# Value products of neighbourhood attention one item later, a ring of eight for the exponentials, and another place for the output weights

## The chip, the cores and the metric

The kernel runs on the 8 cores of one Trainium2 chip. Each core computes one sequence of the batch; nothing is exchanged between cores. The metric is the device time of the slowest core in microseconds (us), as the median of several runs.

## The reference

One encoder block for a sequence of 4096 tokens with 1024 channels. What matters here:

```python
h = rms_norm(x, norm1_g)
proj = h @ w_in                      # qa ka va | qn kn vn | ga gn
y_a = dilated_group_attention(...)   # three groups, merged by their denominators
# neighbourhood attention: 8 heads of 64 on a grid of 64 x 64 tokens;
# each query sees 8 rows x 16 columns of keys
s = einsum(q, k) * hd ** -0.5 + rpb[row offset, column offset]
s = where(column in window, s, -inf)
y_b = einsum(softmax(s), v)
x = x + (sigmoid(ga) * (y_a @ w_a) + sigmoid(gn) * (y_b @ w_b)) @ w_out
x = x + expert_choice_ffn(rms_norm(x, norm2_g))   # 16 experts, 512 tokens each
```

## The kernel before

The program is one block with an instruction list for each engine, in stages: A and B (norm and the combined projection), C (dilated attention), D (neighbourhood attention), E (branch and output projections, second norm, router logits), F (selection of the tokens of each expert), G (experts). In each stage every engine has its own function (`D_pe`, `D_act`, `D_dve`, `D_pool`, `D_sp`), whose order is written out by hand; semaphores tie them together. PE is TensorE, ACT ScalarE, DVE VectorE, POOL GpSimd.

**Stage D** has 128 items G: 4 pairs of heads (hp) x 8 strips of key rows (i) x 4 groups of 16 key columns (m, the fastest). An item covers 128 keys (8 rows x 16 columns) and all queries that can see them: up to 15 rows x 31 columns = 465, for two heads, 930 columns in all. For m = 0 it is 24 columns wide, for m = 3 it is 23. The work of one item:

- `D_pe` (L1157): two matmuls of scores, keys on the partitions, into PSUM `spn[G % 2]`. They wait until the exponential of item G-2 has been read out (`d_exp`).
- `D_act` (L1180): one exponential of the scores into `ptn[G % 7]` (`d_exp`).
- `D_dve` (L1205): a multiplication in place by the exponential of the bias table `Ep` (`d_mul`); two instructions for i = 0 and 7. The tables also hold the zeros of the window.
- `D_pe` again, through `D_pv` (L1137): value products into `yb` and denominators (products with ones) into `db`, both in PSUM. The queries of one item fall into two **blocks** of 8 query rows. So the products of an item are made in two parts: the "low" part (`na_low`), which goes to block 8 hp + i, DLAG items behind the scores and after a wait for `d_mul`, and the "high" part (`na_high`), which opens the next block, DLAG + 4 items behind the scores.

A pass G of the loop in `D_pe` is thus: scores of G, high part of G - DLAG - 4, low part of G - DLAG. There are 33 blocks, two PSUM places for them. Block B is complete with the low part of item 4B + 3 (`d_blk`). Then its denominators are inverted: for B % 4 == 1 by two reciprocals on VectorE (L1213, `blk_dve`), one after the multiplication of pass 4B + 3 + DLAG and one a pass later; else by a logarithm and an exponential on ScalarE (L1190, L1192), after the exponential of pass 4B + 3 + DLAG. In pass 4B + 5 + DLAG VectorE multiplies `yb` by the result into `attnT` (L1223, `d_att`). The first product of a block waits for the `d_att` of the block two before it, since it takes over its PSUM place.

Four times (G = 34, 40, 46, 52) ScalarE also takes the exponential of a bias table (L1104). `D_pool` issues weight conversions for the experts (DRAM to DRAM, L234 and L236), each after a wait for scores, and at k = 64 waits for 64 multiplications and then issues the eight transfers of the output weights `WO` (L1116), which stage E reads as 512 matmuls (L1390). `D_sp` loads q and k of later pairs of heads and the first gates.

SBUF is laid out by hand. In the region M_S (36 KB): q2b and k2b from 0 to 16 KB, the bias tables Ep0 and Ep1 from 22 KB to 35.5 KB, `WO` from 16 KB to 32 KB (its transfers overwrite Ep0 and Ep1, hence the wait). The seven `ptn` buffers of 1860 bytes are in the region M_W. In stage C three buffers of its own ring `pt` lay at M_S + 16 KB to 22 KB. In stage E `mT` lies at M_S from 0 to 16 KB.

Of the kernel before, what the change touches and what calls it, by code (L numbers as in the profile page):

```python
# [11 lines left out]
BF16 = mybir.dt.bfloat16  # L12
I32 = mybir.dt.int32
AF = mybir.ActivationFunctionType
# [4 lines left out]
D = 1024  # L19
# [97 lines left out]
K = 1024  # L117
# [7 lines left out]
M_W = 144 * K  # L125
M_S = 160 * K


def build_program():
# [35 lines left out]
    def at(name, off, shape, dtype):  # L165
        uid[0] += 1
        n = 4 if dtype in (F32, I32) else 2
        for k in shape[1:]:
            n *= k
        assert ARENA + off + n <= nc.sbuf_usable_end, (name, off, n)  # L170
        return nc.alloc_sbuf_tensor_at("sb%d_%s" % (uid[0], name), list(shape), dtype, offset=ARENA + off)

    def ring_at(name, off, n, shape, dtype):
        size = 4 if dtype in (F32, I32) else 2
        for k in shape[1:]:
            size *= k
        size = (size + 31) // 32 * 32
        return [at("%s%d" % (name, i), off + i * size, shape, dtype) for i in range(n)]
# [8 lines left out]
    with ExitStack() as es:  # L187
# [829 lines left out]
        q2 = [at("q2a", M_V2, [128, S], BF16), at("q2b", M_S, [128, S], BF16)]  # L1017
        k2 = [at("k2a", M_V2 + 8 * K, [128, S], BF16), at("k2b", M_S + 8 * K, [128, S], BF16)]
        Ep = [at("Ep%d" % hp, (M_S + 22 * K if hp < 2 else M_V1) + (hp % 2) * 6912, [128, 2, 1728], BF16) for hp in range(4)]
        ptn = ring_at("ptn", M_W, 7, [128, 2, 464 + 1], BF16)  # L1020
        rdn = [at("rdn0", M_W + 13216, [128, 512], F32), at("rdn1", M_V1 + 13824, [128, 512], F32)]
        PA = at("PA", M_V0, [128, 2, D], BF16)
        PB = at("PB", M_V0 + 4 * K, [128, 4, D], BF16)
        g2r = at("g2r", M_V0 + 12 * K, [128, D], F32)
        WO = at("WO", M_S + 16 * K, [128, 8, D], BF16)
        sg = [at("sg0", M_HT + 48 * K, [128, 16, 512], BF16), at("sg1", M_V2, [128, 16, 512], BF16)]
        esD = ExitStack()
        yb = pring(esD, "yb", 2, [128, 8, 64], F32)
# [1 line left out]
        spn = pring(esD, "spn", 2, [128, 2, 512], F32)  # L1030
# [4 lines left out]
        d_exp = sem("d_exp")  # L1035
# [10 lines left out]
        sg_ld = sems("sg_ld", 2)  # L1046
        NGD = 4 * 32
        NBLK = 4 * 8 + 1
        DLAG = 2

        def blk_dve(B):
            return B % 4 == 1
# [53 lines left out]
        def D_pool(e):  # L1106
# [3 lines left out]
            for k in range(4, NGD, 3):  # L1110
                e.wait_ge(d_s, k)
                convert_next(e, 1)
                if 64 <= k < 67:
                    e.wait_ge(d_mul, 64)
                    for c in range(8):
                        e.dma_start(out=WO[:, c, :], in_=wo_d[c * 128:(c + 1) * 128, :]).then_inc(wo_ld, 16)  # L1116
            convert_next(e, N_CONV)

        def D_pv(e, n, part, blk, fresh, first, last):

            hp, i, m = n // 32, (n % 32) // 4, n % 4
            r0, nr, br = part
            ncol, c0 = NA_NCOL[m], NA_COL0[m]
            if first and blk >= 2:
                e.wait_ge(d_att, blk - 1)

            seen = NA_COL0[m - 1] + NA_NCOL[m - 1] - c0 if fresh and m else 0
            spans = [(0, seen), (seen, ncol)] if seen else [(0, ncol)]
            for is_den in (False, True):
                bank = (db if is_den else yb)[blk % 2]  # L1130
                for (f, t) in spans:
                    for s_ in range(2):
                        ps_ = slice(64 * s_, 64 * s_ + 64)
                        h = 2 * hp + s_
                        lhsT = ones64 if is_den else Vn[:, i * 4 + m, h * 64:(h + 1) * 64]
                        p3 = ptn[n % 7][:, s_, r0 * ncol:(r0 + nr) * ncol].rearrange("p (r c) -> p r c", c=ncol)
                        ins = e.matmul(bank[ps_, br:br + nr, c0 + f:c0 + t], lhsT=lhsT, rhs=p3[:, :, f:t], start=first, stop=last and t == ncol)  # L1137
            if last:
                ins.then_inc(d_blk, 1)
# [34 lines left out]
        def D_act(e):  # L1174
            for G in range(NGD + DLAG + 4):
                if G < NGD:
                    i, m = (G % 32) // 4, G % 4
                    w = NA_NROW[i] * NA_NCOL[m]
                    e.wait_ge(d_s, G + 1)
                    e.activation(out=ptn[G % 7][:, :, 0:w], in_=spn[G % 2][:, :, 0:w], func=AF.Exp, scale=0.125).then_inc(d_exp, 1)  # L1180
                if G in (34, 40, 46, 52):
                    D_bias_exp(e, 4 + (G - 34) // 6)
                B = (G - 3 - DLAG) // 4
                if (G - 3 - DLAG) % 4 == 0 and 0 <= B < NBLK and not blk_dve(B):
                    nr = blk_rows(B)
                    e.wait_ge(d_blk, B + 1)
                    if B >= 2:
                        e.wait_ge(d_att, B - 1)
                    rd_ = rdn[B % 2][:, 0:nr * 64]
                    e.activation(out=rd_, in_=db[B % 2][:, 0:nr, :].rearrange("p r c -> p (r c)"), func=AF.Ln).then_inc(d_ln, 1)  # L1190
                    e.wait_ge(d_ln, rd_cnt[B])
                    e.activation(out=rd_, in_=rd_, func=AF.Exp, scale=-1.0).then_inc(d_rda, 1)  # L1192

        def D_dve(e):
            att = attnT[:].rearrange("p h t -> p (h t)")
            for G in range(NGD + DLAG + 6):
                if G < NGD:
                    hp, i, m = G // 32, (G % 32) // 4, G % 4
                    ncol, vo = NA_NCOL[m], NA_TOFF[NA_TAB[m]]
                    if G % 32 == 0:  # L1200
                        e.wait_ge(d_eb, 2 * hp + 2)
                    e.wait_ge(d_exp, G + 1)
                    for (r0, nrow, tr) in na_bias(i):
                        p_ = ptn[G % 7][:, :, r0 * ncol:(r0 + nrow) * ncol]
                        ins = e.tensor_tensor(out=p_, in0=p_, in1=Ep[hp][:, :, vo + tr * ncol:vo + (tr + nrow) * ncol], op=ALU.mult)  # L1205
                    ins.then_inc(d_mul, 1)
                for half in range(2):
                    B = (G - 3 - DLAG - half) // 4
                    if (G - 3 - DLAG - half) % 4 == 0 and 0 <= B < NBLK and blk_dve(B):
                        hr = slice(4 * half, 4 * half + 4)  # L1210
                        if half == 0:
                            e.wait_ge(d_blk, B + 1)
                        e.reciprocal(out=rdn[B % 2][:, 256 * half:256 * half + 256], in_=db[B % 2][:, hr, :]).then_inc(d_rdv, 1)  # L1213
                B = (G - 5 - DLAG) // 4
                if (G - 5 - DLAG) % 4 == 0 and 0 <= B < NBLK:
                    nr = blk_rows(B)
                    t0 = 0 if B == 0 else (8 * B - 4) * 64
                    e.wait_ge(d_blk, B + 1)
                    if blk_dve(B):
                        e.wait_ge(d_rdv, 2 * rd_cnt[B])  # L1220
                    else:
                        e.wait_ge(d_rda, rd_cnt[B])
                    e.tensor_tensor(out=att[:, t0:t0 + nr * 64], in0=yb[B % 2][:, 0:nr, :].rearrange("p r c -> p (r c)"),  # L1223
                                    in1=rdn[B % 2][:, 0:nr * 64], op=ALU.mult).then_inc(d_att, 1)
# [765 lines left out]
```

## Time and profile before

| | us |
|---|---|
| median of 3 runs | 2181.31 (2180.48 to 2184.57) |
| the profiled execution | 2168.94 |
| span of its slowest core (core 3) | 2167.4 |
| spans of all cores | 2144.3 to 2167.4 |
| stage D, 918 to 1083 | 165 |

Busy shares of core 3 over the span: TensorE 91%, ScalarE 48%, VectorE 45%, GpSimd 27%. The profile is of one execution on the slowest of its cores. A wait line names who waited and who ended the wait; a timeline line has start, duration, engine, source line, what is written and read, the shape, how many instructions are merged in it, and in brackets the idle time ahead of it with what ended it. The granted clock of TensorE is given as a share of full speed. Where a wait is for several semaphores, the profile puts it down to the one that came last.

### The profile page before, as it was taken

Reading aid. Unit: us, or ns where it says so; the run is one execution under the profiler, and the core shown is the slowest. Engines: PE = TensorE matmul, PEld = TensorE weight load, DVE = VectorE, ACT = ScalarE, POOL = GpSimd, SP = SyncE. Lnnn points to the kernel's source line nnn. Section 1 sums busy time; section 2 is a strip of 40 time slices with the busy share of each in tenths; the row PEclk is TensorE's granted clock in tenths of the full one; section 3 lists DMA queues with packets and bytes.
Section 4 is the critical chain, followed back from the end, with each engine's and each line's share of the span. In section 5 each row is a group of like instructions: output and inputs, shape, how many; then the busy total and the mean of one; then the engine's idle time right before and its main releaser. Section 6 shows DMA issues by size and latency. Waiting matters only on the chain.

```text
span 2167.4 us, 42016 instructions; the slowest of 8 cores (2144.3 to 2167.4 us)
## 1 busy us (share of the span) xinstructions
PE 1970.9 (91%) x14163; PEld 1084.5 (50%) x14163; DVE 982.9 (45%) x1676; ACT 1036.7 (48%) x1694; POOL 579.0 (27%) x688
## 2 busy tenths in 40 slices
PE   5999998999999988777789997469999999999997
PEld 4964444457444455444456664434444444444443
DVE  3658995451000067776677774653222232222211
ACT  5557777862233358778735556213222222222321
POOL 4336663111111110112143331223131222313221
PEclk9999999999999967988899999579999999999999
DMA  9639999999998796878766764918999999899994
GB/s 244 206 72 137 141 128 154 146 160 153 160 173 149 139 214 162 178 137 162 125 198 226 249 210 156 225 47 158 251 196 216 247 145 259 179 219 190 239 163 65
DMA packets 140191, 378.07 MB, mean 174 GB/s; under 512 B 14544, under 2 KB 57680, under 8 KB 124368
## 3 DMA queue, kind: packets, MB, share of 16 engines
q0 software_dynamic: 58688, 170.69, 51.7%
q1 hardware_dynamic: 68912, 192.11, 29.6%
q10 hardware_dynamic: 12384, 12.58, 1.9%
q8 instruction: 121, 1.98, 0.4%
q14 instruction: 86, 0.70, 0.1%
HBM read 395.00 MB, written 157.29 MB: 255 GB/s over the span
## 4 chain that ended last, share of the span: by engine, by line
PE 74%; DVE 8%; ACT 5%; issue 5%; DMA 4%; POOL 3%; DVEq 0%; POOLq 0%; another core or an unknown queue 0%; ACTq 0%; SPq 0%
PE ps_psA L500 15%; PE ps_psG L1817 10%; PE ps_psG L1795 10%; PE ps_psG L1801 10%; PE ps_psA L496 6%; PE ps_psX L1390 5%; POOL sb_t L708 3%; PE ps_psE L1407 2%; PE ps_yd L910 2%; PE ps_sps L879 2%; ACT sb_ptn L1180 2%; DVE sb_stg L682 2%; DMA sgT<-sb_stg 1%; DMA sb_wbf<-w_in 1%; PE ps_tpF L1378 1%
## 5 line engine op out<-in xcount | busy, mean ns | idle before, releaser
L500 PE MATMUL ps_psA<-sb_hT,sb_wbf 128*128 128x512 bf16 x2304 | 526.8, 381 | 11.5 <-ACT sb_stg L611 6.0
L500 PEld LDWEIGHTS ps_psA<-sb_hT,sb_wbf 128*128 128x128 bf16 x2304 | 225.7, 98 | 275.8 <-issue 16.5
L1894 DVE TENSOR_TENSOR sb_actT<-sb_sa,ps_psG 128x512 bf16<-128x512 f32 x128 | 88.0, 688 | 474.9 <-PE ps_psG L1801 474.9
L1795 PE MATMUL ps_psG<-sb_xinT,sb_wgu 128*128 128x512 bf16 x1024 | 241.8, 379 | 1.0 <-DVE sb_xinT L1866 1.0
L1801 PE MATMUL ps_psG<-sb_xinT,sb_wgu 128*128 128x512 bf16 x1024 | 241.9, 379 | 0.0
L1841 ACT ACTIVATE sb_sa<-ps_psG 128x512 f32<-128x512 f32 x128 | 76.4, 597 | 317.1 <-PE ps_psG L1795 317.1
L1817 PE MATMUL ps_psG<-sb_wdn,sb_actT 128*128 128x512 bf16 x1024 | 224.5, 380 | 1.2 <-DVE sb_actT L1894 1.2
L1729 POOL DMA_INDIRECT out<-sb_yst,sb_idx_all x64 | 101.0, 1578 | 304.2 <-ACT sb_yst L1857 294.6
L1801 PEld LDWEIGHTS ps_psG<-sb_xinT,sb_wgu 128*128 128x128 bf16 x1024 | 100.2, 98 | 120.8
L1817 PEld LDWEIGHTS ps_psG<-sb_wdn,sb_actT 128*128 128x128 bf16 x1024 | 99.8, 98 | 119.3 <-issue 2.8
L1795 PEld LDWEIGHTS ps_psG<-sb_xinT,sb_wgu 128*128 128x128 bf16 x1024 | 99.0, 98 | 118.6 <-issue 1.2
L1857 ACT ACTIVATE sb_yst<-ps_psG,sb_gate_all 128x512 f32<-128x512 f32 x128 | 87.7, 687 | 141.7 <-PE ps_psG L1817 135.2
L992 DVE TENSOR_TENSOR sb_pt<-sb_pt,sb_cstb 128x768 bf16<-128x768 bf16 (+2 forms) x64 | 38.4, 605 | 255.3 <-ACT sb_pt L938 254.8
L496 PE MATMUL ps_psA<-sb_wbf,sb_hT 128*128 128x256 bf16 x1280 | 147.0, 275 | 7.3 <-DMA sb_wbf<-w_in 6.1
L611 ACT ACTIVATE sb_stg<-ps_psA 128x512 bf16<-128x512 f32 x128 | 75.9, 597 | 150.7 <-PE ps_psA L500 133.4
L496 PEld LDWEIGHTS ps_psA<-sb_wbf,sb_hT 128*128 128x128 bf16 x1280 | 130.6, 111 | 17.8 <-issue 8.3
L1719 POOL DMA_INDIRECT sb_xg<-h,sb_idx_all x64 | 70.5, 1101 | 251.1 <-DVE sb_idx_all L1668 208.0
L708 POOL TENSOR_TENSOR sb_t<-sb_qnb,sb_cosT 128x512 f32<-128x512 bf16 x96 | 111.6, 1163 | 75.9 <-DVE sb_stg L682 70.0
L1305 POOL TENSOR_TENSOR sb_mT<-sb_m,sb_m 128x256 bf16<-128x256 f32 x128 | 91.7, 728 | 141.9 <-DVE sb_m L1343 141.7
L1390 PE MATMUL ps_psX<-sb_WO,sb_mT 128*128 128x512 bf16 x512 | 115.6, 379 | 0.0
L617 ACT ACTIVATE sb_sqb<-ps_psA 128x512 bf16<-128x512 f32 x160 | 95.5, 597 | 40.7 <-PE ps_psA L500 34.7
L629 ACT ACTIVATE sb_rstd<-sb_lnb 128x512 f32<-128x512 f32 x160 | 100.8, 630 | 28.2 <-DVE sb_stg L668 4.4
(161 smaller groups left out, 3052.5 us busy)
## 6 DMA issues: line engine op xcount, KB each, us to landing
sb_wgu<-wcv SPq DMA_DIRECT2D x36, 1024.0 KB, 17.6
sb_xt<-x SPq DMA_DIRECT2D x64, 512.0 KB, 5.7
qkT<-sb_stg SPq DMA_DIRECT2D x80, 256.0 KB, 10.8
wcv<-w_gate POOLq DMA_DIRECT2D x72, 256.0 KB, 10.0
wcv<-w_up POOLq DMA_DIRECT2D x72, 256.0 KB, 6.7
wcv<-w_down POOLq DMA_DIRECT2D x72, 256.0 KB, 7.7
sb_wdn<-wcv SPq DMA_DIRECT2D x18, 1024.0 KB, 19.1
sgT<-sb_stg SPq DMA_DIRECT2D x64, 256.0 KB, 7.0
```

Source lines behind the costliest of these rows:

```text
L496: ins = e.matmul(ps[:, 0:CW], lhsT=tok(hT[:, c, :]), rhs=wb_[:, c, :], start=(c == 0), stop=(c == 7))
L500: ins = e.matmul(ps[:], lhsT=wb_[:, c, j * 128:(j + 1) * 128], rhs=hT[:, c, tb * 512:(tb + 1) * 512], start=(c == 0), stop=(c == 7))
L617: e.activation(out=sqb[q % 3][:], in_=ps[:], func=AF.Square).then_inc(b_sq, 1)
L629: e.activation(out=rstd[q % 2][:], in_=lnb[q % 2][:], func=AF.Exp, scale=-0.5).then_inc(b_rstd, 1)
L708: e.tensor_tensor(out=t1[d % 2][:], in0=qnb[d % 3][:], in1=cosT[:, tb * 512:(tb + 1) * 512], op=ALU.mult).then_inc(b_t1, 1)
L1305: e.tensor_tensor(out=mT[tb % 2][:, ob, hf * 256:(hf + 1) * 256], in0=m1[q % 2][:], in1=m2[q % 2][:], op=ALU.add).then_inc(e_mT, 1)
L1390: ins = e.matmul(psX[ch][:], lhsT=mT[tb % 2][:, c, a * 128:(a + 1) * 128], rhs=WO[:, c, ch * 512:(ch + 1) * 512], start=(c == 0), stop=(c ...
L1729: e.indirect_dma_start(out=out_d, out_offset=bass.IndirectOffsetOnAxis(ap=idx_all[:, x, sc:sc + 1], axis=0), in_=yst[sc][:], in_offset=Non ...
L1795: ins = e.matmul(pa[:], lhsT=wgu[2 * k_][:, c, fsl], rhs=xT[:, c, :], start=(c == 0), stop=(c == 7))
L1801: ins = e.matmul(pu[:], lhsT=wgu[2 * k_ + 1][:, c, fsl], rhs=xT[:, c, :], start=(c == 0), stop=(c == 7))
L1817: ins = e.matmul(psG[i % 5][:], lhsT=aT[:, fc, sc * 128:(sc + 1) * 128], rhs=wdn[k_][:, fc, ch * 512:(ch + 1) * 512], start=(fc == 0), sto ...
L1894: e.tensor_tensor(out=actT[x % 2][:, 4 * fh + fc, :], in0=sa[q % 3][:], in1=psG[i % 5][:], op=ALU.mult).then_inc(g_at, 1)
```

## The change

Three constants of stage D change together. `DLAG` goes from 2 to 3: every value product, every logarithm and reciprocal of a denominator and every closing multiplication is written one pass later against scores, exponentials and bias multiplications. The ring `ptn` gets an eighth buffer, at M_S + 16 KB, and is indexed modulo 8. `WO`, which began there, begins at M_S + 20 KB instead and ends at 36 KB.

```diff
-        ptn = ring_at("ptn", M_W, 7, [128, 2, 464 + 1], BF16)
+        ptn = ring_at("ptn", M_W, 7, [128, 2, 464 + 1], BF16) + [at("ptn7", M_S + 16 * K, [128, 2, 464 + 1], BF16)]
...
-        WO = at("WO", M_S + 16 * K, [128, 8, D], BF16)
+        WO = at("WO", M_S + 20 * K, [128, 8, D], BF16)
...
-        DLAG = 2
+        DLAG = 3
...
-                        p3 = ptn[n % 7][:, s_, r0 * ncol:(r0 + nr) * ncol].rearrange("p (r c) -> p r c", c=ncol)
+                        p3 = ptn[n % 8][:, s_, r0 * ncol:(r0 + nr) * ncol].rearrange("p (r c) -> p r c", c=ncol)
...
-                    e.activation(out=ptn[G % 7][:, :, 0:w], in_=spn[G % 2][:, :, 0:w], func=AF.Exp, scale=0.125).then_inc(d_exp, 1)
+                    e.activation(out=ptn[G % 8][:, :, 0:w], in_=spn[G % 2][:, :, 0:w], func=AF.Exp, scale=0.125).then_inc(d_exp, 1)
...
-                        p_ = ptn[G % 7][:, :, r0 * ncol:(r0 + nrow) * ncol]
+                        p_ = ptn[G % 8][:, :, r0 * ncol:(r0 + nrow) * ncol]
```

## Rows read from the trace of the kernel before

**Rows 1.** Windows: stage D (918 to 1083) and part of stage E; busy us by engine, clock, DMA.

```profile
918.00:1083.00 165.00, 126.14 (x1708) 67.78 (x1708) 113.31 (x208) 129.19 (x181) 27.68 (x55) 0.85 0.78 142
...
1100.00:1300.00 200.00, 198.68 (x1644) 132.99 (x1643) 149.22 (x309) 115.32 (x172) 75.24 (x106) 1.00 0.68 227
```

**Rows 2.** List of waits inside stage D: who waited for whom, us, times, longest.

```profile
ACT sb_ptn L1180 <- PE ps_spn L1157: 23.6, 36, 1.9
PE ps_spn L1157 <- ACT sb_ptn L1180: 19.7, 19, 6.0
PE ps_yb L1137 <- DVE sb_ptn L1205: 19.6, 22, 1.2
ACT sb_rdn L1190 <- DVE sb_attnT L1223: 5.7, 6, 1.2
...
PE ps_yb L1137 <- DVE sb_attnT L1223: 0.3, 1, 0.3
```

**Rows 3.** Groups of instructions by form inside stage D: busy us, mean ns, idle before.

```profile
L1180 ACT ACTIVATE sb_ptn<-ps_spn 128x930 bf16<-128x930 f32 x48 | 44.2, 939 | 12.9 <-PE ps_spn L1157 12.6
...
L1213 DVE RECIPROCAL sb_rdn<-ps_db 128x256 f32<-128x256 f32 x16 | 27.9, 1747 | 0.0
...
L1180 ACT ACTIVATE sb_ptn<-ps_spn 128x720 bf16<-128x720 f32 x24 | 18.6, 775 | 1.7 <-PE ps_spn L1157 1.1
...
L1180 ACT ACTIVATE sb_ptn<-ps_spn 128x690 bf16<-128x690 f32 x24 | 17.9, 745 | 0.0
```

**Rows 4.** Timeline of VectorE around an event: start us, us, instruction.

```profile
1014.07 0.58 DVE L1205 TENSOR_TENSOR sb_ptn<-sb_ptn,sb_Ep 128x930 bf16<-128x930 bf16 x1
...
1016.23 0.45 DVE L1205 TENSOR_TENSOR sb_ptn<-sb_ptn,sb_Ep 128x690 bf16<-128x690 bf16 x1
1016.60 0.68 DVE L1223 TENSOR_TENSOR sb_attnT<-ps_yb,sb_rdn 128x512 bf16<-128x512 f32 x1
```

**Rows 5.** Timeline of TensorE in the same stretch.

```profile
1010.32 0.38 PE L1157 MATMUL ps_spn<-sb_q2a,sb_k2a 64*128 64x465 bf16 x2
...
1011.08 0.38 PE L1157 MATMUL ps_spn<-sb_q2a,sb_k2a 64*128 64x465 bf16 x2
...
1011.88 0.33 PE L1157 MATMUL ps_spn<-sb_q2a,sb_k2a 64*128 64x345 bf16 x2
...
1012.95 0.33 PE L1157 MATMUL ps_spn<-sb_q2a,sb_k2a 64*128 64x360 bf16 x2
...
1014.80 0.29 PE L1137 MATMUL ps_yb<-sb_ptn,sb_Vn 128*64 128x217 bf16 x2 [1.17 <-DVE sb_ptn L1205]
...
1015.12 0.38 PE L1157 MATMUL ps_spn<-sb_q2a,sb_k2a 64*128 64x465 bf16 x2
...
1016.83 0.27 PE L1137 MATMUL ps_yb<-sb_ptn,sb_Vn 128*64 128x161 bf16 x2 [1.04 <-DVE sb_ptn L1205]
```

**Rows 6.** Timeline of ScalarE: the event, then an ordinary block from 1021.17.

```profile
1006.11 0.95 ACT L1180 ACTIVATE sb_ptn<-ps_spn 128x930 bf16<-128x930 f32 x1 [0.83 <-PE ps_spn L1157]
...
1015.60 0.95 ACT L1180 ACTIVATE sb_ptn<-ps_spn 128x930 bf16<-128x930 f32 x1 [1.44 <-PE ps_spn L1157]
1017.32 0.60 ACT L1190 ACTIVATE sb_rdn<-ps_db 128x512 f32<-128x512 f32 x1 [0.78 <-DVE sb_attnT L1223]
...
1021.17 0.95 ACT L1180 ACTIVATE sb_ptn<-ps_spn 128x930 bf16<-128x930 f32 x1 [0.35 <-PE ps_spn L1157]
1022.01 0.59 ACT L1190 ACTIVATE sb_rdn<-ps_db 128x512 f32<-128x512 f32 x1
...
1023.23 2.27 ACT L1180 ACTIVATE sb_ptn<-ps_spn 128x930 bf16<-128x930 f32 x3
1025.85 0.95 ACT L1180 ACTIVATE sb_ptn<-ps_spn 128x930 bf16<-128x930 f32 x1 [0.35 <-PE ps_spn L1157]
```

**Rows 7.** Output weights: their use in stage E and their DMA issues.

```profile
L1390 PE MATMUL ps_psX<-sb_WO,sb_mT x512: 376/379/379, 1102.7 to 1341.7; 128*128 128x512 bf16 x171
L1116 POOL DMA_DIRECT2D sb_WO<-w_out x8: 542/562/593, 1000.8 to 1004.5; - x8
```


## The prediction

> **What bounds the kernel now.** I read the busy time by stage first. Neighbourhood attention (stage D) fills 165 us, from 918 to 1083: TensorE is busy for 126 of them, ScalarE for 129, VectorE for 113, and none is full. Behind it stage E keeps TensorE busy for 198.7 of 200 us [rows 1]. So a microsecond won in D moves E forward, and everything behind E starts on E's end; no transfer that E or the expert stage waits for is paced by anything later than D. What D saves, the program saves.
>
> Next the list of waits inside D [rows 2]. Its large entries form a ring. TensorE waits 19.6 us for VectorE's bias multiplications (the value products read them), TensorE waits 19.7 us for exponentials (the scores have two PSUM buffers; 6.0 of this is the stage's start), ScalarE waits 23.6 us for scores, and 5.7 us ahead of the logarithm of a denominator. VectorE is named as releaser of that last one, but the code waits there for a finished block of value products, so it is TensorE that was late.
>
> Then the timelines, in a typical stretch of 16 items, 69 to 85. I write E, M, S for exponential, multiplication and scores of an item; step n of TensorE is S n and the value products that follow it, "high" (upper rows, older item) and then "low". Every fourth block has its denominator inverted on VectorE, with two reciprocals of 1.747 us, 16 in all, so eight such **events** [rows 3]. In one of them M74 starts at 1014.07, M75 2.16 us later [rows 4]. Low 74 waits 1.17 us for M74, low 75 waits 1.04 us for M75 [rows 5]. ScalarE shows the price: it idles 1.44 us ahead of E77 and 0.78 ahead of the logarithm, which wants low 75 [rows 6]. In an **ordinary** block ScalarE runs E81, logarithm and exponential of a denominator, and E82 to E84 without a pause, and idles only 0.35 us ahead of E85: a period of 4.68 us [rows 6]. E69 to E85 took 19.74 us [rows 6].
>
> **Units for the working.** Exponentials take 0.939, 0.745 and 0.775 us for columns m = 1 and 2, m = 3, m = 0 [rows 3]. Three in a row take 2.27 [rows 6], 0.09 each less than their sum, so I space them 0.85, 0.66 and 0.69. From the start of a logarithm to the next E it is 1.22 (1022.01 to 1023.23), from E to the logarithm 0.84 [rows 6]. S77 to E77 is 0.48 (1015.12 and 1015.60) [rows 5, 6]. An end on one engine to a start on the next I take as 0.15 (M75 ends 1016.68, its product starts 1016.83) [rows 4, 5], 0.10 from ScalarE to VectorE. Unhindered steps of TensorE are 0.76, 0.80 and 1.07 (starts 1010.32, 1011.08, 1011.88, 1012.95) [rows 5]. Which columns make a step long shifts by one with the lag: now steps m = 0 and 1 take 1.07 and m = 2 and 3 0.80.
>
> **Part 1, the lag of three with the ring of eight.** Scores, exponentials and multiplications keep their order. Value products, logarithms, reciprocals and the closing multiplications (att) all move one item later against them. No instruction is added and none is longer. A ring of eight is what the order needs: S n now stands behind high n-8. Three things follow.
> (a) Low n needs M n one step later: one item more of cover for a late multiplication.
> (b) The logarithm of the block after an event needs low 75, and M75 now has one reciprocal ahead of it, not two.
> (c) att of a block still comes before the first high product that overwrites its PSUM, three items after the multiplication ahead of it. This wait gained nothing. Value products had a slack of two and now have three, att had three and keeps three, and it ends later than the multiplication. So it is next in line, and in step 79 it has low 76, S80 and through S80 E80 queued behind it.
>
> The working, E70 at 0, all in us. Logarithm 0.84, E71 2.06, E72 2.72. S72 1.09 (E70 ends 0.94), S73 2.95 (E71 ends 2.80), S74 4.02. E73 3.43, E74 4.50. So an ordinary block has a period of 4.50 against 4.68: the logarithm now sits where TensorE's two long steps are. S75 4.82, S76 5.62, S77 6.69, S78 7.76, S79 8.56. E75 5.35, E76 6.10, E77 7.17, E78 8.24, each 0.48 behind its scores or spaced as above. VectorE: M74 5.54, then reciprocal, M75 7.70 (2.16 later, as in rows 4), which ends 8.15, in time for low 75 in step 78. So the logarithm follows E78 without a pause at 9.08, and E79 comes at 10.30. After the second reciprocal M76 at 9.73 (7.70 + 0.45 + 1.58), att 10.18 to 10.86. In step 79 TensorE waits from 8.86 to 11.01 for att, then 0.50 of products: S80 11.51, E80 11.99, where ScalarE was free at 10.96. S81 12.58, E81 13.06, E82 14.13. One more ordinary block: E86 18.63. **Period of 16 items 18.63 against 19.74, 1.11 saved, times 8 = 8.9 us.** Of this 0.36 is the two ordinary blocks and 0.75 the event. TensorE's two stalls of 2.2 us together become one of 2.15; what is won is on ScalarE.
>
> Bounds of this term: if the event keeps its length, only the ordinary blocks count, 16 x 0.18 = 2.9 us. If ScalarE idled for nothing but its 4.33 us per block (0.84 + 1.22 + 2.27; a block whose reciprocal is on VectorE has 1.22 less), 16 items would take 16.1 and 29 us would be saved; the two score buffers exclude that, since S n waits for E n-2 as before. I take the worked value.
>
> **Part 2, ends of the stage.** The ramp sees S3 ahead of the first value products, which covers TensorE's wait for E1; the drain has one item more of value products after the last scores (about 0.6 us), where now TensorE waits for the last multiplications. These two I set against each other: 0, with 1 us either way.
>
> **Part 3, output weights 4 KB higher, eighth buffer.** Same eight transfers from the GpSimd queue, same wait (64 multiplications). Moved past nothing: in that queue the weight conversions stand behind them as before. They are issued at 1000.8 to 1004.5, and the first product that reads them is at 1102.7 [rows 7]: 98 us of cover, of which D's shortening takes at most 15. The new tile lies where stage C's ring lay, whose readers are done. Cost 0; without the cover it would be their time to land, paid once. The bias tables' place is overwritten only after their last reader, as before.
>
> **Sum.** The profiled execution took 2168.94 us (span 2167.4, 1.5 around it). Less 8.9 gives 2160. The median of the runs is 2181.31, 12.4 above that execution, for reasons the change doesn't touch, so I carry the difference over: 2181.3 - 8.9 = 2172.4.
>
> **The rivals.**
> *Same, the gain goes to the new wait.* For it: att's wait keeps its slack of three, and the two score buffers let TensorE run no further ahead; the whole gain of the event hangs on ScalarE being fed in time. Against it: (b) holds whatever att does. Price: 2.9 us saved, 2178.4. The change would then not do what it says, since an eighth place doesn't help where the scores' buffers decide. The Trainium skill (Perfetto Trace Analysis, Optimization Strategy) reads repeating gaps as a possible sign of too few buffers; rows 2 have such gaps on both kinds of buffer, scores and exponentials, and only one kind grows here.
> *Faster still, by the clock.* The granted clock in D is 0.85 of full, in E, where TensorE hardly waits, 1.00 [rows 1]; so in D it is at 1.2 GHz for part of the time and at 2.4 GHz for the rest. 0.85 as a mix of the two levels is 30% of 165 us, 50 us or ten blocks, at the low one. If a block there is TensorE's and no longer ScalarE's and takes 5.1 us (an estimate: the 3.70 us of unhindered steps [rows 5] and somewhat over a third more), it loses 0.4 us against 4.68 us: 4 us in all, 13 saved with the forecast's 9, 2168. Against it: my working leaves TensorE as long a stall as before, only in one piece. The Trainium skill (TensorE: Matmul & The Clock Gate, A second HAM failure mode) has it that small, frequent waits of TensorE between groups of matmuls make its clock swing between the levels; row and rule agree, and by the rule fewer waits would give this rival its 4 us.
> *Slower.* One mechanism: att in every ordinary block. There att ends at 4.73 in my working and step 75 wants it at 5.12; a margin of 0.24 after the hand-over, and S76 can be 1.1 us late before ScalarE notices. If VectorE is so much later than its rows say that att comes over 1.3 us late, each further 0.5 us costs 16 x 0.5 = 8 us, with no gain left at the events: 2189. It decides from att ending at 6.1 after E70. Against it: VectorE is busy for 113 of 165 us [rows 1] and TensorE's waits for att come to 0.3 us, once [rows 2].
>
> **How the numbers follow.** Forecast (6 to 11 saved) 0.52; gain eaten 0.20; clock 0.19; slower 0.06; none of these 0.03. A measurement of this kernel can tell about 0.2% from no change, 4.4 us. Faster: nearly all of forecast and clock, 0.71. Same: the eaten gain and the rest of the forecast, 0.22. Slower 0.07. The range must hold the forecast, the eaten gain at 2178.4 and most of the clock case, and the median itself moves by some 2 us: 2164 to 2180.
>
> **What would show it.** Right: D shorter by 9 us; TensorE's waits for the multiplications gone or nearly, and in their place 8 waits of about 2 us for att; ScalarE's wait ahead of logarithms gone; ordinary blocks at 4.50; E80 after an event, not E77, being the late one. Wrong: multiplications still ending TensorE's waits, ordinary blocks at 4.68, or a clock in D that differs much from 0.85.

## The result, and the profile after

| | before | after |
|---|---|---|
| median of 20 runs, us | 2181.26 | 2175.42 |
| the profiled execution, us | 2168.94 | 2174.18 |
| spans of the cores, us | 2144.3 to 2167.4 | 2143.9 to 2172.6 |
| stage D, mean of the 8 cores, us | 165.4 | 157.2 |

The ratio of the changed kernel to the one before is 0.997, with a 95% interval of 0.9959 to 0.9981: 4.1 to 8.9 us less. A few executions of either kernel, in which the cores of one die or of both ran at a lower clock, took 2286 to 2485 us; ratios leave such ones out. The forecast was 8.9 less, all of it in stage D. I measure D on each core from the start of its first exponential to the end of its last value product. Averaged over the eight cores of each profiled execution, D is 8.2 us shorter. Dilated attention (C, 162.5 before and 162.4 after), E (259.3, 259.3), the selection (F, 90.6, 90.7) and the experts (G, 732.6, 733.1) are as before. Stages A and B, where nothing was changed, ended at 748.1 in the one execution and at 756.1 in the other. Over all kernels below that end wanders between 748 and 759; this is why the profiled execution of the changed kernel is the longer one though its D is shorter. So I compare D by its own length, and the program by the ratio.

Windows of the changed kernel, core 4 (its D begins at 927.3); columns as in [rows 1], which they answer:

```profile
927.30:1083.90 156.60, 119.79 (x1709) 67.34 (x1710) 114.17 (x208) 128.69 (x180) 27.69 (x55) 0.84 0.87 152
1100.00:1300.00 200.00, 198.19 (x1642) 132.87 (x1643) 149.32 (x312) 114.28 (x172) 75.29 (x105) 1.00 0.71 227
```

The work is nearly the same, 128.7 us of ScalarE against 129.2 and 114.2 of VectorE against 113.3, in 156.6 us instead of 165; the clock is 0.84 against 0.85. E is untouched.

Waits in D of the same core, against [rows 2]:

```profile
PE ps_spn L1157 <- ACT sb_ptn L1180: 19.8, 18, 6.0
ACT sb_ptn L1180 <- PE ps_spn L1157: 17.9, 26, 1.6
PE ps_yb L1137 <- DVE sb_attnT L1223: 15.9, 8, 2.1
ACT sb_rdn L1190 <- PE ps_db L1137: 6.6, 8, 3.2
PE ps_yb L1137 <- DVE sb_ptn L1205: 3.7, 8, 0.6
```

TensorE's wait for multiplications fell from 19.6 to 3.7 us, and the wait for att rose from 0.3 to 15.9, in 8 waits, one per event. ScalarE's wait ahead of logarithms must be read with care. [Rows 2] has only the part that is put down to VectorE. The same list of before has this line too:

```profile
ACT sb_rdn L1190 <- PE ps_db L1137: 3.0, 3, 1.1
```

Together 8.7 us before. Of the 6.6 us after, one wait of 3.2 comes behind the last exponential, where the stage drains. Counted up to the last exponential, the mean of the cores fell from 7.3 to 2.2 us. So this wait went for the greater part.

One event, at the same items as [rows 4 to 6] (E70 starts at 1011.30 here). TensorE:

```profile
1014.23 0.38 PE L1157 MATMUL ps_spn<-sb_q2a,sb_k2a 64*128 64x465 bf16 x2 [0.97 <-ACT sb_ptn L1180]
...
1015.09 0.38 PE L1157 MATMUL ps_spn<-sb_q2a,sb_k2a 64*128 64x465 bf16 x2
...
1015.85 0.33 PE L1157 MATMUL ps_spn<-sb_q2a,sb_k2a 64*128 64x345 bf16 x2
...
1016.66 0.33 PE L1157 MATMUL ps_spn<-sb_q2a,sb_k2a 64*128 64x360 bf16 x2
...
1017.47 0.38 PE L1157 MATMUL ps_spn<-sb_q2a,sb_k2a 64*128 64x465 bf16 x2
...
1018.33 0.38 PE L1157 MATMUL ps_spn<-sb_q2a,sb_k2a 64*128 64x465 bf16 x2
...
1019.45 0.27 PE L1137 MATMUL ps_yb<-sb_ptn,sb_Vn 128*64 128x161 bf16 x2 [0.44 <-DVE sb_ptn L1205]
...
1022.09 0.28 PE L1137 MATMUL ps_yb<-sb_ptn,sb_Vn 128*64 128x192 bf16 x2 [1.58 <-DVE sb_attnT L1223]
...
1022.55 0.33 PE L1157 MATMUL ps_spn<-sb_q2a,sb_k2a 64*128 64x360 bf16 x2
```

These are S73 to S78, low 75, high 76's first product and S80. The steps from S73 to S77 are 0.86, 0.76, 0.81 and 0.81. VectorE:

```profile
1018.85 0.46 DVE L1205 TENSOR_TENSOR sb_ptn<-sb_ptn,sb_Ep 128x690 bf16<-128x690 bf16 x1
...
1020.88 0.48 DVE L1205 TENSOR_TENSOR sb_ptn<-sb_ptn,sb_Ep 128x720 bf16<-128x720 bf16 x1
1021.27 0.68 DVE L1223 TENSOR_TENSOR sb_attnT<-ps_yb,sb_rdn 128x512 bf16<-128x512 f32 x1
```

M75, M76 and att. ScalarE, the event and the block after it:

```profile
1013.36 6.40 ACT L1180 ACTIVATE sb_ptn<-ps_spn 128x690 bf16<-128x690 f32 x8
1020.41 0.60 ACT L1190 ACTIVATE sb_rdn<-ps_db 128x512 f32<-128x512 f32 x1 [0.65 <-PE ps_db L1137]
...
1021.63 0.73 ACT L1180 ACTIVATE sb_ptn<-ps_spn 128x690 bf16<-128x690 f32 x1
1022.98 0.77 ACT L1180 ACTIVATE sb_ptn<-ps_spn 128x720 bf16<-128x720 f32 x1 [0.62 <-PE ps_spn L1157]
1024.39 0.95 ACT L1180 ACTIVATE sb_ptn<-ps_spn 128x930 bf16<-128x930 f32 x1 [0.63 <-PE ps_spn L1157]
1025.83 0.95 ACT L1180 ACTIVATE sb_ptn<-ps_spn 128x930 bf16<-128x930 f32 x1 [0.49 <-PE ps_spn L1157]
```

Eight exponentials run without a pause, up to E78; then a pause of 0.65 us ahead of the logarithm, E79, and E80, E81 and E82 each about half a microsecond late.

To compare all kernels I use one table: periods between the starts of exponentials, medians of the eight cores, in us. E69 to E73 is the ordinary block, E73 to E77 and E77 to E81 hold the event, E81 to E85 is the block after it.

| kernel | 69-73 | 73-77 | 77-81 | 81-85 | 69-85 | D |
|---|---|---|---|---|---|---|
| before | 4.68 | 4.80 | 5.58 | 4.68 | 20.02 | 165.4 |
| after | 4.25 | 3.25 | 6.56 | 4.86 | 18.90 | 157.2 |
| placement alone | 4.69 | 4.81 | 5.65 | 4.68 | 20.23 | 165.4 |
| lag four | 4.18 | 3.37 | 5.79 | 4.78 | 18.12 | 154.8 |
| no reciprocals, lag two | 4.68 | 4.68 | 4.68 | 4.68 | 18.74 | 155.0 |
| no reciprocals, lag three | 4.25 | 4.28 | 4.27 | 4.28 | 17.08 | 149.3 |
| half reciprocals, lag three | 4.25 | 3.25 | 5.33 | 4.27 | 17.18 | 146.4 |
| att twice, lag two | 4.92 | 4.81 | 6.67 | 4.69 | 20.86 | 170.1 |
| att twice, lag three | 4.25 | 3.25 | 7.70 | 4.57 | 19.74 | 164.8 |

(Each column is a median by itself, so a row need not add up.) The stretch is one of eight, and they differ; the same for all of D, from E to E:

| kernel | 5-21 | 21-37 | 37-53 | 53-69 | 69-85 | 85-101 | 101-117 | 117-127 |
|---|---|---|---|---|---|---|---|---|
| before | 20.02 | 20.93 | 23.40 | 19.93 | 20.02 | 19.70 | 20.57 | 13.06 |
| after | 19.27 | 20.25 | 21.74 | 18.35 | 18.90 | 18.89 | 20.20 | 10.74 |
| lag four | 19.26 | 18.90 | 21.75 | 18.83 | 18.12 | 18.98 | 19.81 | 9.07 |
| no reciprocals, lag two | 18.54 | 18.83 | 22.10 | 17.76 | 18.74 | 18.68 | 20.02 | 11.79 |
| no reciprocals, lag three | 17.32 | 17.81 | 22.01 | 16.53 | 17.08 | 17.54 | 20.17 | 11.27 |

ScalarE also takes the exponentials of four bias tables, the first in 21 to 37, three in 37 to 53; 117 to 127 is the stage's end.

### The profile page after: what moved, and what is told of

Its sections match the earlier page's. It is cut to its first block, busy times and chain, and to the rows that moved or that the text cites. A ratio compares the mean times of both kernels' runs of the same rounds, so it can differ in the third digit from the quotient of the medians.

```text
span 2172.6 us, 42016 instructions; the slowest of 8 cores (2143.9 to 2172.6 us)
## 1 busy us (share of the span) xinstructions
PE 1966.1 (90%) x14163; PEld 1082.8 (50%) x14163; DVE 984.2 (45%) x1676; ACT 1036.3 (48%) x1694; POOL 579.1 (27%) x688
## 4 chain that ended last, share of the span: by engine, by line
PE 75%; DVE 8%; ACT 5%; issue 5%; DMA 4%; POOL 2%; DVEq 0%; another core or an unknown queue 0%; POOLq 0%; ACTq 0%; SPq 0%
PE ps_psA L500 15%; PE ps_psG L1817 10%; PE ps_psG L1795 10%; PE ps_psG L1801 10%; PE ps_psA L496 6%; PE ps_psX L1390 5%; PE ps_psE L1407 2%; ACT sb_ptn L1180 2%; PE ps_yd L910 2%; PE ps_sps L879 2%; POOL sb_t L708 2%; DMA sgT<-sb_stg 2%; DMA qkT<-sb_stg 1%; PE ps_tpF L1378 1%; DMA sb_wbf<-w_in 1%
## 6 DMA issues: line engine op xcount, KB each, us to landing
wcv<-w_gate POOLq DMA_DIRECT2D x72, 256.0 KB, 10.4
```

## The experiments

**The placement alone.** The changed kernel with the old lag:

```diff
-        DLAG = 3
+        DLAG = 2
```

> The change with its lag put back to two: the ring of eight and the output weights 4 KB higher stay. Theory (the lag does it all): ratio to the kernel before 1.000 within 0.001, stage D at 165 us, the waits for the bias multiplications back at 17 to 20 us. Rival (the placement matters, by another buffer or another address): a ratio off 1.000 by 0.002 or more, or stages A and B, which end at 748 us on the mean of the cores before and at 756 after, ending again at 756.

Measured: D 165.4, ratio 0.9994 (0.9935 to 1.0053). The wait list of D (core 3) is that of before:

```profile
PE ps_yb L1137 <- DVE sb_ptn L1205: 16.7, 21, 1.2
```

The eighth buffer and the new place of the output weights by themselves leave D as it was, and stages A and B end at 749.1, not at 756; the lag does what is seen in D. The ratio's interval is wide: for the whole program it would not show a few microseconds.

**Lag four, with a ring of nine.**

```diff
-        DLAG = 3
+        DLAG = 4
...
-        ptn = ring_at("ptn", M_W, 7, [128, 2, 464 + 1], BF16) + [at("ptn7", M_S + 16 * K, [128, 2, 464 + 1], BF16)]
+        ptn = ring_at("ptn", M_W, 7, [128, 2, 464 + 1], BF16) + [at("ptn%d" % (7 + i), M_S + 16 * K + 1888 * i, [128, 2, 464 + 1], BF16) for i in range(2)]
```

> The changed kernel with a lag of four and a ring of nine. Theory: the wait that is now last in an event is that for the closing multiplication (att), whose slack is three items whatever the lag, and ordinary blocks are already ScalarE's; so nothing more is won: ratio to the kernel before 0.996 to 0.998 like the changed kernel, stage D within 1.5 us of its 157, eight waits of about 2 us for att still there. Rival (late bias multiplications still hold value products back after an event): stage D 3 to 5 us shorter again, ratio 0.995 or less.

Measured: D 154.8, 2.4 shorter than with three; ratio to before 0.9924 (0.988 to 0.9968). Its waits in D, core 1:

```profile
PE ps_yb L1137 <- DVE sb_attnT L1223: 21.1, 19, 2.9
PE ps_yb L1137 <- DVE sb_ptn L1205: 0.5, 1, 0.5
```

My expectation missed: I had put D within 1.5 us of 157 and the rival 3 to 5 us below it, and it lies between the two. The middle of the ratio, 16.6 us less than before, is more than the 10.6 that D is shorter, but the interval begins at 7.0. The waits for multiplications, 3.7 us at lag three, are nearly gone. Ahead of logarithms ScalarE waits 0.2 us in the mean of the cores up to the last exponential, where it was 2.2. The period with the event falls from 6.56 to 5.79 while the wait for att grows.

The short wait behind the first reciprocal, which I had put at zero, thus has a price, but little of the 0.77 us is its own. On three cores of the kernel with the conversions in E (below), where the clock stayed high through item 81 at lag three, the period is 5.89, only 0.10 above lag four. The rest goes with the clock. By the length of the score matmuls it is low from item 80, 81 or 82 on, on all eight cores of the changed kernel, and at lag four on five of eight not before item 83.

The other stretches differ: 1.35 us less in 21 to 37, 0.39 in 101 to 117, nothing (within 0.1) in three, 0.48 more in 53 to 69. The last ten items are 1.7 shorter, and what follows the last exponential is 2.0 longer (6.0 against 4.0, means of the cores). In all 2.4 remain.

**No reciprocals on VectorE, at lag two.** All denominators by logarithm and exponential, kernel before:

```diff
         def blk_dve(B):
-            return B % 4 == 1
+            return False
```

> The kernel before, but every denominator is inverted by logarithm and exponential on ScalarE, none by reciprocals on VectorE: 8 blocks of 1.22 us more on ScalarE. Theory (the reciprocals make the events, and an event costs more than ScalarE's work): all blocks are ordinary, 16 items take 4 x 4.68 = 18.7 us in place of 19.7, stage D about 157 us, ratio 0.996. Rival (ScalarE is the bound already, so its added 9.8 us count): stage D 170 us or more, ratio 1.003.

Measured: D 155.0, every block 4.68, ratio 0.9924 (0.9877 to 0.9971), as the theory had it. Waits in D, core 6:

```profile
PE ps_yb L1137 <- DVE sb_ptn L1205: 1.4, 6, 0.5
PE ps_spn L1157 <- ACT sb_ptn L1180: 32.5, 31, 6.0
```

Eight events cost the kernel before more than 8 x 1.22 us of ScalarE's time would. This single edit is worth 10.4 us of D, more than the change under study. It also raises TensorE's clock: in the mean of the cores the granted clock in D is 0.91, where the kernel before has 0.84 and the changed one 0.83. The blocks are at 4.68 all the same, as the high-clock blocks of the kernel before were.

**No reciprocals on VectorE, at lag three**, the same edit in the changed kernel, first here:

> The changed kernel with every denominator on ScalarE. Theory: no events and ordinary blocks at 4.3 to 4.5 us, 16 items 17.2 to 18.0, stage D 148 to 152 us, ratio to the kernel before 0.993 to 0.995, the wait for att gone from TensorE. Rival (ScalarE is the bound in the changed kernel, as its blocks show no pause): each block pays its 1.22 us in full, stage D 157 + 10 = 167 us, ratio 1.001.

Measured: D 149.3, blocks of 4.25 to 4.28; the profiled execution took 2165.96 us. This run has no ratio. The kernel once more:

> Lag of three with every denominator on ScalarE once more, for its ratio: by the spans' mean, 9 us less than before (2149.5 against 2158.4), 0.995 to 0.996; by stages, D + E 14.6 us less, 0.993. Stops of TensorE in D 4 to 6 us on the mean.

Measured: D 149.0, ratio 0.9955 (0.9937 to 0.9974), median 2163.09 against 2174.83 for the kernel before beside it; the profiled execution took 2155.17. ScalarE, core 4, in an ordinary block:

```profile
998.32 0.60 ACT L1190 ACTIVATE sb_rdn<-ps_db 128x512 f32<-128x512 f32 x1
999.01 0.63 ACT L1192 ACTIVATE sb_rdn<-sb_rdn 128x512 f32<-128x512 f32 x1
999.55 3.16 ACT L1180 ACTIVATE sb_ptn<-ps_spn 128x690 bf16<-128x690 f32 x4
1002.61 0.59 ACT L1190 ACTIVATE sb_rdn<-ps_db 128x512 f32<-128x512 f32 x1
```

From one logarithm to the next it is 4.29 us with no pause: ScalarE is the bound. Without events the lag is worth 155.0 - 149.2 = 5.8 us of D, where 0.40 us for each of 32 blocks would give 12.8. The table by stretches shows where it fails: 1.0 to 1.7 us are won in the plain stretches, 0.1 where ScalarE has the bias tables to do, and nothing from 101 to 117, where TensorE stops, which comes next. The granted clock in D is 0.90 here and 0.91 at lag two.

**Stops without a releaser.** In the last third of D, from item 85 on in the kernels before and after, TensorE stops in mid-pass, with nothing to wait for that the profile names. The longest, core 3 of the changed kernel (timeline, all engines):

```profile
1046.97 0.37 PE L1137 MATMUL ps_yb<-sb_ptn,sb_Vn 128*64 128x120 bf16 x3 [6.59 <-issue]
```

and the windows ahead of and in it:

```profile
1031.00:1039.00 8.00, 7.24 (x116) 4.04 (x114) 5.05 (x13) 6.81 (x11) 0.97 (x2) 0.76 0.93 138
1039.00:1047.00 8.00, 0.58 (x5) 0.26 (x6) 2.21 (x4) 2.25 (x4) 0.49 (x1) 0.66 0.94 145
```

The mean of such idle time over 0.8 us, per core: 1.6 us in D before, 2.9 after, 5.3 and 5.0 in the two runs of the last kernel. The transfer engines are over 0.9 busy there, with the conversions of expert weights. That alone doesn't stop TensorE: on core 3 before they are 0.98 busy from 958 to 978, and there is no such stop. Two kernels move those into E (the second has the edit of `blk_dve` as well):

```diff
@@ D_pool, loop and tail
-                convert_next(e, 1)
...
-            convert_next(e, N_CONV)
@@ E_pool
+                    if q % 2 == 0:
+                        convert_next(e, 1)
...
+            convert_next(e, N_CONV)
```

> The changed kernel with the weight conversions of stage D issued in stage E, one every second step of its GpSimd loop. In D TensorE stood still in the middle of a pass with no releaser in the profile, 0.8 to 6.6 us at a time: mean of the cores 1.6 us before, 2.9 after, all in the stretch where the DMA engines' share is 0.9 and more. Theory (these stops come from full DMA engines, and a faster D gives part of its gain back in them): mean under 1 us, stage D at 154 to 156 us. Rival (they have nothing to do with transfers): 2 to 3 us as before, stage D at 157. In both cases E may grow by its added transfers.

> Lag of three, every denominator on ScalarE, and the conversions of stage D in stage E. With the denominators alone moved, stage D took 149.3 us, of which 5.3 on the mean were stops of TensorE without a releaser. Theory (full DMA engines): these go, stage D 144 to 146 us, and if E stays at 259 us the ratio is 0.990. Rival: stage D at 149, or E longer by as much as D is shorter, ratio 0.993 or more.

Measured: stops 0.0 in both, D 153.9 (3.3 less) and 142.0 (7.3 less). The first is what the counted stops would give, the second 2 us more; shorter stops, of 0.2 to 0.8 us, were another 0.7 there, and where the rest comes from is not shown. Core 3, the changed kernel first, then with the conversions in E:

```profile
1000.00:1060.00 60.00, 42.21 (x606) 23.20 (x601) 40.83 (x71) 44.11 (x64) 7.32 (x15) 0.83 1.01 148
```

```profile
1000.00:1060.00 60.00, 45.86 (x708) 26.85 (x708) 45.87 (x85) 47.65 (x69) 0.00 (x0) 0.89 0.12 37
```

TensorE gets through 708 matmuls instead of 606 in 60 us, but not at the same items (70 to 115 and 78 to the end of D), so the columns to compare are the share of the transfer engines, 1.01 and 0.12, and GpSimd's 15 instructions and none. But E takes 317.8 us instead of 259.3 (ratios 1.0235 and 1.0176). Its waits, core 7 of the first:

```profile
DVE sb_x L1333 <- DMA sb_xt<-x: 46.0, 7, 10.1
...
ACT sb_h2b L1432 <- DMA h<-sb_h2b: 29.8, 5, 7.7
...
DVE sb_m L1343 <- DMA sb_sg<-sgT: 10.8, 3, 8.9
```

E's own loads and stores now stand among the conversions. The Trainium skill says that DMAs issued from several queues run on the same 16 DMA engines and interleave (Trainium Kernel Development and Optimization, Key Constraints); these waits agree, since `x`, `h` and the gates don't come from GpSimd's queue.

So 26 of the conversions were moved past E, behind the loads of the first expert (lag three, no reciprocals, a semaphore of their own):

```diff
+        N_EARLY = N_CONV - 26
...
-                convert_next(e, 1)
+                if k % 2 == 0:
+                    convert_next(e, 1)
```

> Lag of three, every denominator on ScalarE, and of the 47 weight conversions of stage D every second one only (21) stays there; 26, which belong to the last two experts that use them, are issued in stage F and have a semaphore of their own. Theory (TensorE's stops in D come from full DMA engines): stops on the mean under 2 us in place of 5.3, stage D 144 to 146 us in place of 149.3, E and F as before (259, 91), ratio to the kernel before 0.989 to 0.992. Rival (F or the experts' stage pays for the added transfers): D shorter all the same, but F plus the experts' stage 4 us or more longer.

Measured: D 142.7, stops 0.2, E 259.0, but F 137.2 instead of 90.6, and the ratio 1.0112 (1.0089 to 1.0135). One wait holds it (waits from 1310 to 1470, core 0; 56.5 to 60.6 us on the others):

```profile
PE ps_tpG L1768 <- DMA sb_xg<-h,sb_idx_all: 62.6, 1, 62.6
```

The first gather of tokens is issued from GpSimd behind the 26 conversions and waits for them. The theory held for D, the rival for F. The 6.6 us are there to be had, but neither of the two places that I gave the conversions costs less.

**The changed kernel again**, as it is:

> The changed kernel once more. It says whether stages A and B, which ended at 756 us on the mean of the cores in its first profile and at 748 to 750 in those of four other kernels, are late by chance: theory, they end at 747 to 752 now, stage D takes 156 to 159 us, ratio to the kernel before 0.996 to 0.998. Rival (the change makes A and B later and so gives back what D won): 755 us or more again.

Measured: D 156.7, period 18.97, stops 2.8, ratio 0.997 (0.9903 to 1.0036). D repeats within 0.5 us between chips; the end of B doesn't (here two cores reached it at 781 and 782, the other six between 739 and 760). On the six it came no later than before, so nothing shows that the change makes A and B late.

**Half the reciprocals' work.** Changed kernel; each of the two reciprocals of a block inverts 128 of its 256 columns, the other half of these blocks' inverses isn't computed, and att reads the 256 twice:

```diff
-  e.reciprocal(out=rdn[B % 2][:, 256 * half:256 * half + 256], in_=db[B % 2][:, hr, :]).then_inc(d_rdv, 1)
+  e.reciprocal(out=rdn[B % 2][:, 128 * half:128 * half + 128], in_=db[B % 2][:, 4 * half:4 * half + 2, :]).then_inc(d_rdv, 1)
```

> The changed kernel with each reciprocal over 128 columns in place of 256 (the queries of the other half of such a block get inverses that are not theirs). Theory (the event's price in the changed kernel is the wait for att, behind two reciprocals): M76 comes 1.7 us earlier, the wait for att falls from 2.05 to about 0.4 us, an event is 1.0 us shorter, stage D 149 to 151 us. Rival (after an event the step times of TensorE at the low clock hold it back, not att): stage D at 155 us or more.

Measured: D 146.4. Waits in D, core 1:

```profile
PE ps_yb L1137 <- DVE sb_attnT L1224: 6.1, 7, 1.2
```

The wait for att falls from 15.9 to 6.1 us, the event from 6.56 to 5.33, and the block after it from 4.86 to 4.27. D is 10.8 us shorter than with whole reciprocals. The direction is as expected and the size larger: the event gives 8 x 1.23 = 9.8, the block after it, 8 x 0.59 = 4.7, is a part I had not counted, and longer stops (7.9 us) take some back. The gain in the block after the event goes with the clock: the score matmuls of items 80 to 84 run at the high clock on seven of the eight cores, where the changed kernel has low ones on all eight.

**att twice.** If att ends TensorE's wait at lag three and not at lag two, an att of double length must cost more at three. In blocks whose reciprocals are on VectorE the same multiplication is made once more ahead of the real one, which waits for it:

```diff
+                    if blk_dve(B):
+                        e.tensor_tensor(out=att[...], in0=yb[B % 2][...], in1=rdn[B % 2][...], op=ALU.mult).then_inc(d_twice, 1)
+                        e.wait_ge(d_twice, rd_cnt[B])
```

> The kernel before, with the closing multiplication (att) of the eight reciprocal blocks done twice, 0.8 us more of VectorE in each event. Theory (with a lag of two the late bias multiplications end the waits and att has room): stage D longer by 0 to 1.5 us, 165 to 167. Rival (VectorE's work in an event counts wherever it stands): 6 us longer, 171.

> The changed kernel with the same doubled att. Theory (with a lag of three att is what an event waits for): all 0.8 us of each of the eight count, stage D about 6 us longer than 157, 161 to 164. Rival (the wait named for att is in truth one for bias multiplications or the clock): under 2 us longer.

The added multiplication moves the real one by 0.78 us. Measured at lag two: D 170.1, 4.7 longer, where 0 to 1.5 was expected. Waits in D, core 1, and the event on its TensorE:

```profile
PE ps_yb L1138 <- DVE sb_ptn L1206: 18.4, 19, 1.2
...
PE ps_yb L1138 <- DVE sb_attnT L1228: 5.7, 8, 0.8
```

```profile
1001.62 0.27 PE L1138 MATMUL ps_yb<-sb_ptn,sb_Vn 128*64 128x161 bf16 x2 [1.09 <-DVE sb_ptn L1206]
...
1003.01 0.28 PE L1138 MATMUL ps_yb<-sb_ptn,sb_Vn 128*64 128x192 bf16 x2 [0.79 <-DVE sb_attnT L1228]
```

Measured at lag three: D 164.8, 7.6 longer, about 0.95 us per event. Waits in D, core 4:

```profile
PE ps_yb L1138 <- DVE sb_attnT L1228: 22.0, 8, 2.8
```

At lag three the added time is paid in full: att is the bound of an event. The table's 1.14 us (7.70 against 6.56) is more than the 0.78 added, because the medians stand for different places where the clock fell. Where it fell earliest, the period is 6.91 in the changed kernel (three cores) and 7.70 or 7.71 here (six cores), 0.79 apart. At lag two more than half is paid (0.59 of 0.78 us per event). In the kernel before, att ended at 1017.28 ([rows 4]: 1016.60 + 0.68) and the high product that needs it started at 1017.42: it was 0.1 us from being the bound.

## Why the prediction was right or wrong

**All saved time in D, carried to the end one to one.** Right. D lost 8.2 of 165.4; from the end of B to the end of the program the mean core took 1410.3 before and 1402.6 after, 7.7 less. The ratio's interval, 4.1 to 8.9 us, holds both 8.2 and the forecast at its very end. The median, 5.8 us lower, is 3.0 above the forecast. What of this is the wander of the end of B (756.1 and 757.8 in the two runs of this kernel, 758.8 in one other, 748 to 753 in the rest) and what is chance is not settled by these runs.

**The period, 1.11 us saved in 16 items.** In the stretch of the working the size was right (1.12), its parts weren't: two errors of opposite sign nearly cancelled, which is luck. The step that failed is "unhindered steps of TensorE are 0.76, 0.80 and 1.07". The long ones were hindered. Weight loads of TensorE before, from the high to the low part of one step (the low one is item 70's), and after, at such a step in an ordinary block of core 4:

```profile
1009.59 0.17 PEld L1137 LDWEIGHTS ps_db<-sb_ptn,sb_cstb 128*64 128x64 bf16 x4
1009.97 0.14 PEld L1137 LDWEIGHTS ps_yb<-sb_ptn,sb_Vn 128*64 128x64 bf16 x2 [0.20 <-issue]
```

```profile
954.39 0.17 PEld L1137 LDWEIGHTS ps_db<-sb_ptn,sb_cstb 128*64 128x64 bf16 x4
954.50 0.11 PEld L1137 LDWEIGHTS ps_yb<-sb_ptn,sb_Vn 128*64 128x64 bf16 x2
```

Before, the weight load of the low product starts 0.38 us after that of the high one, 0.11 after M70 has ended (it starts at 1009.21 and takes 0.65 us), and the profile calls the gap "issue"; after, it follows the high one's at 0.11. So (a) was worth more than I gave it: a block of four steps is 3.24 us, not 3.70. The ordinary block became 4.25 to 4.28, which is ScalarE's own work without a pause (I had put that at 4.33), where I had 4.50.

**The block after the event** took the excess back, and this is the second error: 4.86 against 4.50. My working kept TensorE's steps at one length throughout. But after its wait TensorE runs at the low clock, as its own rows show, where the same pair of score matmuls takes 0.57 instead of 0.38:

```profile
1023.72 0.57 PE L1157 MATMUL ps_spn<-sb_q2a,sb_k2a 64*128 64x465 bf16 x2
...
1025.16 0.57 PE L1157 MATMUL ps_spn<-sb_q2a,sb_k2a 64*128 64x465 bf16 x2
```

S81 to S82 is 1.44 us, S73 to S74 0.86. The half-reciprocal kernel has shorter waits and a block of 4.27 there. The price can be read off one pair of rows. E77 to E85, first on core 2 of the kernel with the conversions in E, the only one of 24 cores with this lag and these reciprocals that kept the high clock there, then on core 4 of the changed kernel:

```profile
1011.80:1021.90 10.10, 6.62 (x108) 3.64 (x104) 8.32 (x13) 8.56 (x12) 0.00 (x0) 1.00 0.28 53
```

```profile
1017.90:1029.20 11.30, 8.22 (x108) 4.40 (x108) 8.49 (x13) 8.67 (x12) 1.81 (x4) 0.85 1.05 150
```

The same 108 matmuls take 10.1 and 11.3 us (the second time with a stop of 0.27 us among them). On that core E69 to E85 is 17.66 us, where 18.63 was forecast and the changed kernel has 18.90. So the shorter steps alone would have won some 2 us in this stretch, and the clock took about half of it back.

**The event: (b) and (c).** (c) was right to a few tenths: counted from E70, att at 9.97 to 10.65 (forecast 10.18 to 10.86), S80 at 11.25 (11.51), E80 at 11.68 (11.99); 8 waits for att, 15.9 us in all, where 8 x 2.15 was forecast. (b) was right for the most part: the wait ahead of logarithms fell from 7.3 to 2.2 us. It did not go altogether, because of "M75 ends 8.15, in time for low 75 in step 78". M75 did end at 8.01, but S78 came at 7.03, not 7.76, since the steps are shorter. So low 75 waits 0.44 us and the logarithm 0.65 (0.19 on the core that kept the high clock). E73 to E81 is 9.81 (3.25 + 6.56) against 9.63 by my working (13.06 - 3.43). Lag four, which removes these waits, is 2.4 us better in D, in part by the clock.

**"att had three and keeps three"** is true of items and misleading for the time. att twice at lag two shows that in an event both deadlines were nearly tied; moving the value products gained one item for the multiplications and nothing for att, so at once att was the bound.

**Times 8, and the ends of the stage.** The stretches didn't gain alike: 0.75 and 0.68 in the first two, 1.66 and 1.58 in the next, then 1.12, 0.81, 0.37. That is 7.0 for seven stretches where 7 x 1.11 = 7.8 was forecast. The low gain after item 85 goes with the **stops**, which were in no part of my sum (1.6 us before, 2.9 after). The ends, put at 0, gave about 1.3: the stage's last ten items became 2.3 us shorter (13.06 to 10.74), the ramp to E5 0.3, and the products after the last exponential 1.3 longer (4.0 against 2.7), where I had reckoned with 0.6. Together 8.3, mostly from medians, against 8.2 by the stage's own length.

**Part 3 at no cost** was right: placement alone 165.4 and 0.9994.

**The rivals.** The gain was not eaten by the new wait: the period fell as much as forecast. The clock gave nothing (0.83 in D in the mean of the cores, 0.84 before), but it isn't idle in the matter. It is the events that hold it down: without them it is 0.91 and 0.90 at lags two and three, with half the reciprocals' work 0.90. And one stall of 2 us is not the same as two of 1.1, as my working took it: in items 80 to 84 the changed kernel has score matmuls at the low clock on all eight cores, the kernel before on two. The Trainium skill (TensorE: Matmul & The Clock Gate, A second HAM failure mode) says that frequent short idling of TensorE between groups of matmuls makes its clock swing between the levels. The trace agrees in that the clock rises with the events gone, and adds that one wait of 2 us per event, with one of 0.44 ahead of it, was enough. att was not late in ordinary blocks.

## What to carry to other kernels

A step that repeats without a wait in the list may still hold a wait too short for it: compare the gap between two weight loads with the same gap elsewhere before calling a duration unhindered. When a lag moves one consumer of a slow engine, compute the deadline in time of every other consumer; here the next was within 0.1 us. Ask too what gathering two short stalls into one does to the clock: here the blocks behind it ran low. And ask what the slow operation costs by removing it: moving the reciprocals to ScalarE (D 155.0) was worth more than hiding them better (157.2), and with both D is 149; that kernel, at 0.9955, was measured faster than the one before, and its D is 8 us shorter than the changed one's.

## What was not expected of the hardware

TensorE stopped for up to 6.6 us in the middle of a pass while transfers were over 0.9 busy, and never (0.0 us) where the conversions were taken away. That they are needed for the stops is shown. The traces also point to the path, the supply of instructions. All 129 stops over 0.8 us in the D of these 14 runs stand ahead of the same nine places in TensorE's own list, whatever the time: counted in matmuls behind the first one of D, 527, 646, 1000, 1117, 1234, 1353, 1471, 1589 and 1710 (up to one more at lag two), mostly 117 to 121 apart. The page of the changed kernel lists a transfer queue of the kind "instruction":

```profile
q8 instruction: 121, 1.98, 0.4%
```

In D one packet of it, 16 KB, comes about every 11 us, and 128 of the 129 stops end 0.6 to 1.6 us after such a packet has landed. For the 6.6 us above it landed at 1045.65, and TensorE went on at 1046.97. No experiment moved these packets, so this is a reading of the traces and not a proof.

The stops do not simply grow as D gets shorter. They are 1.6, 2.9, 5.0 and 7.9 us at D of 165, 157, 149 and 146, but 1.5 with lag four (D 154.8), 2.4 without reciprocals at lag two (155.0) and 1.7 with att twice at lag three (164.8).

And 26 conversions issued from GpSimd ahead of a gather held it up: issued at 1397.5, it let TensorE go on at 1458.4, 61 us later, where the kernel before took 8 (1419.5 to 1427.4). TensorE's wait was 62.6 us and F 46.6 longer. The transfer engines were full at the time, so whether it was the order of the queue or their load isn't separated.
